# Last four tiles of the first down stage transposed on TensorE, and x loaded three tiles ahead

### What is the reference?

```python
# D_MODEL 1024, D_FF 2816, SEQ 2048, MEM_LEN 256
x = x + 0.5 * swiglu(rmsnorm(x, ffn1_norm), ffn1_w1, ffn1_w3, ffn1_w2)   # swiglu: (silu(h@w1) * (h@w3)) @ w2
h = rmsnorm(x, mix_norm)
u = h @ w_in                         # q | k | v | ret gate | lru x | lru gate
...                                  # chunkwise retention, conv + RG-LRU, gates sigmoid(h @ w_branch_gate + b)
x = x + merged @ w_out
hq, m = rmsnorm(x, xattn_norm), rmsnorm(mem, mem_norm)
...                                  # cross-attention over mem
x = x + 0.5 * swiglu(rmsnorm(x, ffn2_norm), ffn2_w1, ffn2_w3, ffn2_w2)
return rmsnorm(x, final_norm)
```

### What was edited?

Tiles 12 and 13 go the way of 14 and 15: TensorE transposes them in the mixer, right behind XA 0 0 and XA 0 1, ScalarE empties 12 and VectorE 13, and they have normalised buffers of their own (at 40 and 42 KB). In SyncE's loop the load behind tile tt is that of tile tt + 3 into tile tt's own buffer, after tile tt's park has landed; before, it was that of tile tt + 2 into the buffer of tile tt - 1, after that tile's park. The loads of the memory's rows (mem, the norm's row) on SyncE, and of the second LRU weights and the second gate weights on GpSimd, stand behind their loops. The rest of the diff, left out here, counts the semaphores anew.

```diff
@@ -249,7 +249,7 @@
 
 def mixer_order():
 
-    o = [("XA", 0, 0), ("XA", 0, 1), ("QK", 0, 0), ("QK", 0, 1), ("TX", 14), ("TX", 15), ("GP", 0, 1)]
+    o = [("XA", 0, 0), ("XA", 0, 1), ("TX", 12), ("TX", 13), ("QK", 0, 0), ("QK", 0, 1), ("TX", 14), ("TX", 15), ("GP", 0, 1)]
     o += [("QK", 0, 2), ("XA", 1, 0), ("XA", 1, 1), ("QK", 0, 3), ("GP", 0, 0)]
     o += [("GR", 0, 0), ("GL", 0, 0), ("GR", 0, 1), ("GL", 0, 1), ("GR", 0, 2), ("GP", 0, 2), ("GR", 0, 3), ("GP", 0, 3)]
     for u in range(16):
@@ -352,7 +352,7 @@
 assert sorted(x for x in START_DVE if x[0] == "p") == sorted(n.lower() for n in PLAIN) == sorted(x for x in START_ACT if x[0] == "p")
 PLAIN_LAST = [max(PLAIN[n] for n in PLAIN if n[1] == str(m)) for m in range(5)]
 W_USES = [5, 5, 4, 4, 4]
-TRD_NX, TRD_NQ = (4, 4, 3, 3), (6, 6, 5, 5)
+TRD_NX, TRD_NQ = (3, 3, 3, 3), (5, 5, 5, 5)
 PARK1 = (6, 5, 5, 0)
 
 
@@ -495,7 +495,7 @@
             self.at = NORM_AT[name]
 
     N1 = Norm("n1", (128, 130, 132, 134), 44, 60)
-    NX = Norm("nx", (56, 58), 199, 60)
+    NX = Norm("nx", (56, 58, 40, 42), 199, 60)
     NMEM = Norm("nm", (44, 48), 46, 100)
     NQ = Norm("nq", (165, 167, 169, 171), 173, 176)
     NF = Norm("nf", (165, 167, 169, 171), 173, 136)
@@ -657,14 +657,18 @@
             w.wait_ge(S.to, 64)
             w.wait_ge(S.hn, NORM_AT["nf"] + 16)
 
+    def nx_hb(tt):
+
+        return NX.hb[tt - 14 if tt >= 14 else tt - 10 if tt >= 12 else tt % 2]
+
     def ht_ready(w, tb):
 
         for tt in range(4 * tb, 4 * tb + 4):
-            if tt < 14:
+            if tt < 12:
                 w.wait_ge(S.trd[tt % 4], 16 * (tt // 4 + 1))
         if tb == 3:
-            w.wait_ge(S.hta, 9)
-            w.wait_ge(S.htd, 9)
+            w.wait_ge(S.hta, 10)
+            w.wait_ge(S.htd, 10)
 
 
 
@@ -938,10 +942,10 @@
                 chain(e, out, [(gw[:, kk, :], hT(tb, kk)) for kk in range(KC)]).then_inc(S.gp, 1)
             elif k == "TX":
                 tt = x[1]
-                transpose_tile(tt, NX.hb[tt % 2], NX.at + tt, b, (S.htd, 9) if tt % 2 else (S.hta, 9))
+                transpose_tile(tt, nx_hb(tt), NX.at + tt, b, (S.htd, 3 + tt // 2) if tt % 2 else (S.hta, 3 + tt // 2))
             elif k == "MN":
                 mt = x[1]
-                transpose_tile(mt, NMEM.hb[mt], NMEM.at + mt, b, (S.htd, 10) if mt % 2 else (S.hta, 10))
+                transpose_tile(mt, NMEM.hb[mt], NMEM.at + mt, b, (S.htd, 11) if mt % 2 else (S.hta, 11))
             else:
                 mem_tile(x, b, out)
 
...
@@ -1296,15 +1300,16 @@
                 w.wait_ge(S.m_out, 16 * h)
                 e.activation(MT.v(kp * 2 * MEM, 2 * MEM), banks[b][:, :], AF.Copy).then_inc(S.mema, 1)
             elif k == "MN" and x[1] == 0:
-                w.wait_ge(S.tr, 19)
+                w.wait_ge(S.tr, 21)
                 empty_transposed(b, MT.v(0, KC, MEM)[:, :, 0:128], 0)
 
         def mixer():
             w.wait_ge(S.kd, len(KD))
             lru_input(0, 0)
             lru_input(0, 1)
-            w.wait_ge(S.tr, 17)
-            empty_transposed(MIX_BANK["TX", 14], hT_tile(hTb, 14), 14)
+            for tt in (12, 14):
+                w.wait_ge(S.tr, tt + 5)
+                empty_transposed(MIX_BANK["TX", tt], hT_tile(hTb, tt), tt)
             w.wait_ge(S.hn, NORM_AT["nx"] + 16)
             filler(("GP", 0, 1))
             lru_input(1, 0)
...
@@ -1698,9 +1703,11 @@
                     centre_v(tt // 2)
                 variance(NX.at + tt, tt)
                 w.wait_ge(S.row_in, 32)
-                if tt >= 2:
+                if 2 <= tt < 12:
                     w.wait_ge(S.trd[(tt - 2) % 4], 16 * ((tt - 2) // 4 + 1))
-                normalise(NX.hb[tt % 2], XR.v((tt % 3) * D, D), NX.row, NX.at + tt, tt)
+                elif tt >= 14:
+                    w.wait_ge(S.trd[(tt - 4) % 4], 16 * ((tt - 4) // 4 + 1))
+                normalise(nx_hb(tt), XR.v((tt % 3) * D, D), NX.row, NX.at + tt, tt)
 
         def conv_count(u):
             return 6 + 3 * u
@@ -1781,10 +1788,12 @@
                 w.wait_ge(S.v_out, 16 * h)
                 e.tensor_copy(MT.v(q * 512, 512), banks[b][:, :]).then_inc(S.memd, 1)
             elif k == "MN" and x[1] == 1:
-                w.wait_ge(S.tr, 20)
+                w.wait_ge(S.tr, 22)
                 empty_transposed(b, MT.v(0, KC, MEM)[:, :, 128:256])
 
         def mixer():
+            w.wait_ge(S.tr, 18)
+            empty_transposed(MIX_BANK["TX", 13], hT_tile(hTb, 13))
             for s in range(3):
                 conv(0, s, 0, TB, s)
             w.wait_ge(S.conv, 3)
...
@@ -2197,14 +2206,14 @@
                     w.wait_ge(S.kd, CENTRED + 12)
                     w.wait_ge(S.wvc_out, 32)
                     load_lru(0)
-                    load_lru(1)
                 if tt == 7:
                     w.wait_ge(S.dn, 16)
                     load_heads(0, 2, wg_d, S.rw_g)
                 if tt == 13:
                     w.wait_ge(S.dn, 24)
                     load_gate(0)
-                    load_gate(1)
+            load_lru(1)
+            load_gate(1)
 
         def rotate(idx, i):
             w.wait_ge(S.qt, 3 * (4 * idx + i + 1))
...
@@ -2436,21 +2445,19 @@
                     value_load(3)
                     w.wait_ge(S.rope_out[0], 32)
                     w.wait_ge(S.rope_out[3], 32)
-                if tt < 14:
+                if tt < 12:
                     w.wait_ge(S.hn, NX.at + tt + 1)
                     e.dma_start_transpose(out=hT_tile(hTb, tt), in_=NX.hb[tt % 2]).then_inc(S.trd[tt % 4], 16)
-                if 1 <= tt < 14:
-                    w.wait_ge(S.hn, NX.at + tt)
-                    w.wait_ge(S.park_out[(tt - 1) % 3], 16 * ((tt - 1) // 3 + 1))
-                    move(XR.v(((tt - 1) % 3) * D, D), rows(x_d, tt + 2), S.x_in[(tt - 1) % 3])
+                if tt < 13:
+                    w.wait_ge(S.hn, NX.at + tt + 1)
+                    w.wait_ge(S.park_out[tt % 3], 16 * (tt // 3 + 1))
+                    move(old, rows(x_d, tt + 3), S.x_in[tt % 3])
                 if tt == 11:
                     w.wait_ge(S.wvc_out, 32)
                     cos_sin(0)
-                if tt == 13:
-                    w.wait_ge(S.dn, 24)
-                    for mt in range(2):
-                        move(MST[mt], rows(mem_d, mt), S.pc_in)
-                    move(NMEM.row, row_ap(5), S.row_in)
+            for mt in range(2):
+                move(MST[mt], rows(mem_d, mt), S.pc_in)
+            move(NMEM.row, row_ap(5), S.row_in)
 
         def cos_sin(idx):
             tb = idx % 4
...
```

More of the change, by code:

```diff
@@ L956, in mem_tile @@
             xw = XW[r % 3]
-            w.wait_ge(S.hta, 10)
-            w.wait_ge(S.htd, 10)
+            w.wait_ge(S.hta, 11)
+            w.wait_ge(S.htd, 11)
             w.wait_ge(S.mema, MEM_ACT["MV", 3] if x[0] in ("MM", "MO") else 0)
@@ L1008, in out_projection @@
                     tt = x[1]
-                    transpose_tile(tt, NQ.hb[tt % 4], NQ.at + tt, b, (S.htd, 11 + tt // 2) if tt % 2 else (S.hta, 11 + tt // 2))
+                    transpose_tile(tt, NQ.hb[tt % 4], NQ.at + tt, b, (S.htd, 12 + tt // 2) if tt % 2 else (S.hta, 12 + tt // 2))
                     continue
@@ L1026, in attention @@
                     if tb < 2:
-                        w.wait_ge(S.hta, 12 + 2 * tb)
-                        w.wait_ge(S.htd, 12 + 2 * tb)
+                        w.wait_ge(S.hta, 13 + 2 * tb)
+                        w.wait_ge(S.htd, 13 + 2 * tb)
                     else:
@@ L1363, in empty @@
                 if tt % 2 == 0:
-                    w.wait_ge(S.tr, 20 + tt + 1)
+                    w.wait_ge(S.tr, 22 + tt + 1)
                     empty_transposed(WOUT_BANK[x], hT_tile(hTb, tt), tt)
@@ L1797, in mixer @@
             filler(("QK", 0, 1))
-            w.wait_ge(S.tr, 18)
+            w.wait_ge(S.tr, 20)
             empty_transposed(MIX_BANK["TX", 15], hT_tile(hTb, 15))
@@ L1848, in norm @@
                 if 4 <= tt < 12:
-                    w.wait_ge(S.tr, 20 + tt - 3)
+                    w.wait_ge(S.tr, 22 + tt - 3)
                 elif tt >= 12:
```

### What does the profiler show before the change?

One profiled execution on the slowest core, in us unless ns is written; L12 is line 12 of the kernel. 1 busy time (PEld: TensorE's weight loads), 2 busy tenths in 40 slices (PEclk: granted clock), 3 DMA queues, 4 the chain that ended last, 5 costly groups with the idle time before them and its releaser, 6 DMA issues.

```text
span 1724.2 us, 26028 instructions; the slowest of 8 cores (1710.4 to 1724.2 us)
## 1 busy us (share of the span) xinstructions
PE 1622.1 (94%) x8058; PEld 778.1 (45%) x8058; DVE 961.2 (56%) x1391; ACT 767.2 (44%) x1266; POOL 745.2 (43%) x736
## 2 busy tenths in 40 slices
PE   4969999999879999999999999999997999999996
PEld 3724444444334554444444544444443444444442
DVE  3745555575255653865766543374676544545764
ACT  3524444311128567557666743345434444442111
POOL 2377767401122643543535254311454767673000
PEclk9989999999989999999999999999999999999998
DMA  8333232877953545451211188065343333338331
GB/s 190 93 49 46 42 50 44 155 189 202 208 153 74 100 79 129 117 115 44 51 36 31 28 206 210 32 228 103 98 129 90 46 50 42 45 45 176 134 123 74
DMA packets 107574, 174.76 MB, mean 101 GB/s; under 512 B 47536, under 2 KB 57776, under 8 KB 105520
## 3 DMA queue, kind: packets, MB, share of 16 engines
q0 software_dynamic: 31680, 62.40, 24.1%
q1 hardware_dynamic: 75760, 110.69, 21.1%
HBM read 184.59 MB, written 40.89 MB: 131 GB/s over the span
## 4 chain that ended last, share of the span: by engine, by line
PE 77%; issue 6%; DVE 5%; DMA 4%; ACT 4%; POOL 3%; SPq 1%; DVEq 0%; POOLq 0%; ACTq 0%
PE bank L614 74%; DMA XR<-x 3%; SPq L2441 1%; POOL WS L2087 1%; PE bank L683 1%; DMA XS<-x 1%; DVE XR L1694 1%; DVE WVM L1618 1%; POOL stat L2069 0%; DVE nxHB L1440 0%; DVE XC L1712 0%; POOL ATP L2222 0%; DMA TW<-w_tail 0%; DMA WSB<-f_w 0%; ACT XC L1204 0%
## 5 line engine op out<-in xcount | busy, mean ns | idle before, releaser
L614 PE MATMUL bank<-hTh,WS 128*128 128x512 f16 (+1 forms) x1648 | 356.6, 363 | 5.8 <-DVE X L1890 3.9
L614 PE MATMUL bank<-SUM,WS 128*128 128x512 f16 x996 | 244.2, 381 | 22.4 <-ACT EV L1160 16.4
L614 PEld LDWEIGHTS bank<-hTh,WS 128*128 128x128 f16 x1648 | 162.7, 99 | 170.0 <-issue 10.1
L614 PE MATMUL bank<-W,HID 128*128 128x512 bf16 x1012 | 222.6, 382 | 4.5 <-DVE XR L1694 4.5
L2069 POOL TENSOR_TENSOR stat<-stat,cst 128x1 f32<-128x1 f32 x82 | 51.5, 629 | 376.7 <-DVE stat L1436 372.9
L2117 POOL TENSOR_TENSOR WS<-WS 128x512 f16<-128x512 f16 x156 | 182.9, 1173 | 22.0 <-DVE WS L1550 5.4
L2130 POOL TENSOR_TENSOR HID<-EV,EV 128x512 bf16<-128x512 f32 x83 | 127.1, 1531 | 116.7 <-ACT EV L1138 116.4
L614 PEld LDWEIGHTS bank<-SUM,WS 128*128 128x128 f16 x996 | 96.9, 98 | 143.7 <-issue 29.4
L614 PEld LDWEIGHTS bank<-W,HID 128*128 128x128 bf16 x1012 | 99.6, 98 | 125.8 <-issue 7.9
L1507 DVE TENSOR_TENSOR EV<-bank,EV 128x512 f32<-128x512 f32 x83 | 57.4, 691 | 145.1 <-PE bank L614 144.3
L614 PE MATMUL bank<-hT,LW 128*128 128x512 bf16 x512 | 122.1, 393 | 3.4 <-DVE hT L1443 3.4
(11 more groups left out here) (261 smaller groups left out, 2724.9 us busy)
## 6 DMA issues: line engine op xcount, KB each, us to landing
WSB<-f_w POOLq DMA_DIRECT2D x78, 256.0 KB, 5.5
W<-f_w POOLq DMA_DIRECT2D x44, 256.0 KB, 8.0
XS<-x SPq DMA_DIRECT2D x16, 512.0 KB, 8.5
XR<-x SPq DMA_DIRECT2D x16, 512.0 KB, 7.6
park<-XR SPq DMA_DIRECT2D x16, 512.0 KB, 6.3
gate_scr<-GU SPq DMA_DIRECT2D x64, 128.0 KB, 2.6
GIN<-gate_scr SPq DMA_DIRECT2D x8, 1024.0 KB, 9.9
X<-park SPq DMA_DIRECT2D x16, 512.0 KB, 6.4
```

The source lines that it names most:

```text
L614: ins = e.matmul(out, l, r, start=(start and i == 0), stop=(stop and i == len(pairs) - 1), skip_group_check=skip)
```

### How long did it take before?

| | us |
|---|---|
| time, median of 3 runs | 1725.31 (1724.02 to 1726.9) |
| time of the profiled execution | 1725.77 |
| its span (core 6, the slowest) | 1724.2 |
| spans of the eight cores | 1710.4 to 1724.2 |
| TensorE (PE) busy | 1622.1 (94%) |
| VectorE (DVE) busy | 961.2 (56%) |
| ScalarE (ACT) busy | 767.2 (44%) |
| GpSimd (POOL) busy | 745.2 (43%) |
| share of PE in the chain that ended last | 77% |
| share of loads of x into XR in that chain | 3% |
| share of DMA transposes (SPq) in that chain | 1% |

### Faster or slower?

Change in run time: -0.66%.

The changed kernel took 1714.57 us (median; before 1726.75 us in the same comparison), a ratio of 0.9934 with a 95% interval of 0.9918 to 0.9951. The forecast was 1713 us. On the chip of the first four experiments many runs had a die at a lower clock and are left out, so the kernel with x three tiles ahead alone keeps one timed run and the one with the x load moved ahead of the transpose keeps two; over the dies without that fault in all their runs, six each, the mean span of a core was 1711.1 and 1704.5 us, and 1718.4 for the kernel before.

The account below looks back on a forecast made before the run. TensorE should bound the changed stage. 6 us from the first stall and 7 us from earlier matmuls at the mixer's start sum to 13 us, of which 12 were taken: 1713 us, range 1706 to 1721.

Parts of the forecast that it names:

- TensorE's first stall, inside the down stage, goes: First down stage: TensorE's stall while VectorE frees banks late should go with x asked for earlier, 6 us.
- x is added to tile 15 right behind its matmuls: End of down stage: normalised tile 15 is ready about 7.5 us earlier, so TensorE's 5.72 us wait goes.
- A load has nearly three tiles of matmuls: SyncE's x loads in the down stage: about 28 us of matmuls to arrive in, instead of less than two tiles.
- The wait for VectorE's copy of tile 15 stays: Mixer's start: VectorE keeps 11.6 us of work plus a 0.7 us copy, so TensorE still waits about 3 us.
- Four tiles without a DMA transpose: SyncE's queue: with x earlier, they give loads more time; the two more cost TensorE 0.6 us each.
- The late loads: LRU and gate weights and the memory's rows, moved behind the loops: the prediction gave them no time.
- The gain passes through the mixer: Behind the down stage: the mixer is TensorE's, so most of 13 us reaches the end; 12 taken.
- The case for slower: SyncE's queue: x loads wait for parks; if both took over 20 us, TensorE starves every tile, 1735 us; slower 0.03.

Follow-up runs that it names:

- the first four experiments: Each against the kernel before: x three tiles ahead alone, 1723.1 us; x load ahead of transpose, 0.9921; tiles 12 and 13 on TensorE, 0.9996; late loads behind loops, 0.9961.

### Why was the prediction right, and where its reasons were not?

**The main cause.** The kernel became 12.2 us faster (1726.75 to 1714.57 us) because the loads of x in the first down stage are issued earlier, and so TensorE no longer waits there for VectorE to add x and free its banks, and waits less at the mixer's start. In the mean of the cores the last of these loads left 1.1 us after the stage's matmuls had ended before, and 3.9 us ahead of their end after the change. That late loads are what was lost is shown by one edit: with nothing but the x load moved ahead of the same tile's DMA transpose in SyncE's queue, two tiles of lead and all else as before, the ratio was 0.9921 (0.9890 to 0.9951), and the down stage and the stretch from there to XA 1 1 together took 170.1 us in the mean of the cores, against 183.3 before and 172.5 in the changed kernel. In the changed kernel itself it is x three tiles ahead together with the late loads moved out of the stage: these two, without tiles 12 and 13 on TensorE, gave 0.9937 (0.9915 to 0.9959), against 0.9934.

- *TensorE's first stall, inside the down stage, goes: 6 us.* Right on core 6, which the prediction read: its down stage went from 160.6 to 153.5 us, and the granted clock of the window with the stall from 0.66 to 1.00. The mean of the cores is less, 3.8 us (157.4 to 153.6), since two cores had next to no such stall. A transpose still holds the queue for 7 to 14 us on every core; with x three tiles ahead the load has the time for it, and that part alone already gave a down stage of 153.6 us.
- *x is added to tile 15 right behind its matmuls, and TensorE's 5.72 us wait for the normalised tile (core 6) goes.* The wait is gone on seven of eight cores. On the slowest core after, the x of tile 15 was loaded only at 478.84 us, its matmuls having ended at 475.2, and 1.49 and 3.74 us of waits stayed.
- *A load has nearly three tiles of matmuls, about 28 us, to arrive in.* This step failed: the last load left 3.9 us ahead of the end of its tile's matmuls in the mean of the cores. A load leaves when its turn comes in SyncE's queue, and the queue ran late: on core 6 it now waited 39.3 us for parks to land, where it had waited 44.0 us for normalised tiles. One wait replaced another of nearly its size, and of the added tile of lead (9.6 us of matmuls) 5 us came through at the end of the stage, where the last load had left 1.1 us behind the matmuls before.
- *The wait for VectorE's copy of tile 15 stays, about 3 us.* Right on four cores (3.07 to 3.10 us); on the others it was 4.13 to 5.36. XA 1 1 was forecast 17.7 us behind the down stage; seven cores show 17.1 to 19.4, the slowest 26.3.
- *Four tiles without a DMA transpose as part of the gain.* No gain clear of the noise. With tiles 12 and 13 moved to TensorE alone the ratio was 0.9996 (0.9975 to 1.0017), and leaving them to the DMA, with the other two parts of the change in place, gave 0.9937 (0.9915 to 0.9959), against the change's 0.9934.
- *The late loads (LRU and gate weights, the memory's rows) had no term in the sum.* They should have had one: moved behind the loops alone they gave 0.9961 (0.9945 to 0.9977), and with x three tiles ahead they shortened the stretch behind the down stage from 22.7 to 18.9 us. With both, parks landed in a median of 5.6 us on core 6, where it was 7.3 with x three tiles ahead alone. Which of these loads it is, the weights' or the memory's rows, was not separated.
- *The gain passes through the mixer, 12 of 13 us.* Right: from XA 1 1 to the tail it is 493.2 us before and 493.3 after, and the two stretches gain 12.5 us on core 6 (185.4 to 172.9) and 10.8 in the mean. That the change's 12.2 us lie so near the forecast of 12 is partly luck: a lead that was far shorter than reckoned, tiles on TensorE that brought nothing clear, late loads that were left out and made up for part of it, and one core, the slowest, that gained little at the end.
- *The case for slower: the queue waits for its own parks, and parks and loads take over 20 us at every tile.* The wait came, but a park took a median of 6.3 us to land on the slowest core and a load of x 5.4, about 12 together; one park took 19.53.

Open: why one transpose on each core holds the queue for 7 to 14 us, in the kernel before as in the changed one. The traces of all eight kernels show what goes with it: on every core the longest hold began between 1.8 us before and 4.8 us after GpSimd issued the loads of the LRU weights (before, on core 6: weights at 435.86, hold at 437.34). With two of these loads in place of four the longest holds were no shorter (7.2 to 14.3 us; 7.0 to 13.8 with four), and no kernel was run without them, so it is not shown that they cause it.

### What carries over to other kernels?

In a queue that issues in order, a load that must be early stands ahead of whatever waits for a result of the same turn; moving one load so gave as much as the three parts of this change. A longer lead that makes the load wait for a store's landing trades one queue wait for another, so count what the queue waits for after the change, not only what it stops waiting for. Take the bytes that nobody needs yet out of a stage whose DMA engines are busy, and test each part of a change alone: here one of three showed no gain of its own.

### What did the runs show of the hardware?

A DMA transpose of a 128 x 1024 bf16 tile held SyncE's queue for a median of 1.3 to 1.5 us, core by core, in the kernel before and of 2.1 to 2.2 in the changed one, and at its longest for 7.2 to 14.3 us (12.56 us on core 6 before, 14.33 us on the slowest core after). A stall of TensorE also cost more than its idle time. On core 6 before it stood still for 4.5 us in the down stage, between 440 and 460 us; the mean granted clock was 1.00 from 440 to 450 us and 0.66 from 450 to 460, so part of that window ran at the lower of the two levels (1.2 of 2.4 GHz), and it held 26 matmuls, where a full window holds 47 or 48. The stage took 160.6 us with this stall and 153.5 us in the changed kernel without it, 7.1 us less.
